# Slabs in pairs of 2 MB over six raw, three rounded and three difference slots, and experts' rows through a DRAM scratch

## Chip, cores and metric

One core of one Trainium2 chip. The metric is the device time of one execution in microseconds, the median of several runs. TensorE's matmuls are called products here, the engines are TensorE (PE), VectorE (DVE), ScalarE (ACT), GpSimd (POOL) and SyncE (SP, which only issues transfers).

## The reference

256 tokens of width 1024 go through two layers in float32. Layer 0: a causal convolution module and a dense SwiGLU of width 2752. Then one K/V projection; layer 1: attention of 16 heads in three dilated groups, and a top-2-of-8 expert SwiGLU of width 3584. The part that the change touches most is the last:

```python
logits = (h @ w_router).astype(jnp.float32)
top_val, top_idx = lax.top_k(logits, TOP_K)
gates = jax.nn.softmax(top_val, axis=-1)
combine = jnp.sum(jax.nn.one_hot(top_idx, N_EXPERTS) * gates[..., None], axis=1)
for e in range(N_EXPERTS):
    y = y + combine[:, e:e + 1] * swiglu(h, w_gate[e], w_up[e], w_down[e])
return x + y
```

## The kernel before

All weights are cut into slabs of 128 x 2048 floats (1 MB; those of the dense gate and up hold 1376 columns). 96 fixed slabs come first, in the order of use: 8 for the convolution's input (S_WIN), 4 for its output (S_WOUT), 32 for dense gate and up (S_FFN), 12 for dense down (S_DOWN), 36 for Q, K and V in two halves of 18 (S_KVQ), 4 for the attention's output (S_WO). Then every expert has 42: for each of 7 chunks of 512 columns two of gate and two of up, then 14 of down.

A product in float32 is made of three in a rounded format. ScalarE rounds a slab (`split_slot`, L834, into `w_hi`), VectorE subtracts the rounded from the raw one (L1229, into `w_lo`), and TensorE multiplies rounded activations by the rounded slab, activations' rests by the rounded slab, and rounded activations by the slab's rest (L477, L478, L482 for the fixed slabs; L754, L755, L759 for the experts'). The activations' rounding and rests are made in the same way by ScalarE and VectorE after TensorE has transposed them (L467). Raw, rounded and rest slabs have four slots each (`RING`), slab i lies in slot i modulo 4. SP loads a slab when the rest of the slab four before it has been made (`lo_done`); ScalarE rounds into a slot when the products of the slab four before are done (`slab_used`). Each engine runs a program whose order is written out by hand; `split_to(n)` says at which point ScalarE or VectorE have handled all slabs below n. So in the convolution module ScalarE calls split_to(7) ahead of the first sigmoid (L931), and VectorE split_to(7) ahead of the gated product (L1298) and split_to(8) ahead of the convolution's taps (L1311); TensorE takes three of eight channel blocks of that convolution as products with diagonal matrices (L555). At the end of dense gate and up VectorE calls split_to(S_DOWN + 2) ahead of the rests of the activations (L1367), and ScalarE split_to(S_DOWN + 2) ahead of the last silu.

In the attention the 16 bias tiles are loaded by SP (L404), each when the scores of two heads before have been added (L1437); between some of them stand slab loads of the second half's projection.

The router gives each token two experts. Per expert there is a job of 128 token rows (an expert with more than 128 tokens gets a further job; there was none in the profiled execution). A job's rows are picked out by 16 products of `h_tok` with a 0/1 matrix `pick` (`gather`, L742, 32 instructions). The expert's result y is copied by VectorE (L1553), and put back by four products with the transposed, weighted 0/1 matrix `put_t` (`scatter`, L776, 8 instructions) into four banks, which VectorE adds to x (L1557, at the end L1605). `put` is made by VectorE (L1584) and transposed by TensorE ahead of that. The jobs run in a loop of four pairs. GpSimd makes the list of jobs (L1188 to L1211), with a wait after each of its small steps.

Of the kernel before, what the change touches and what calls it, by code (L numbers as in the profile page):

```python
# [22 lines left out]
P = 128  # L23
D = 1024
SEQ = 256
# [24 lines left out]
RING = 4  # L50
# [11 lines left out]
BASE = [(S_END - s + RING - 1) // RING for s in range(RING)]  # L62
# [6 lines left out]
def host_constants():  # L69

    ident = np.eye(P, dtype=np.float32)
    before = np.triu(np.ones((P, P), np.float32), 1)
    iota = np.tile(np.arange(P, dtype=np.float32), (P, 1))
    return {"c_ident": ident, "c_before": before, "c_iota": iota}
# [92 lines left out]
def build(nc, a, out):  # L167
# [4 lines left out]
    with ExitStack() as ctx:  # L172
# [12 lines left out]
        raw = sb("raw", [P, RING, SLAB])  # L185
# [54 lines left out]
        with phase() as ph:  # L240
# [12 lines left out]
            put = sb("put", [P, NB, P], where=ph)  # L253
            put_t = sb("put_t", [P, NB, P], where=ph)
# [11 lines left out]
            rank = sb("rank", [P, NB, MAX_JOBS], where=ph)  # L266
            share = sb("share", [P, NB, MAX_JOBS], where=ph)
            over = sb("over", [P, 8, NE], where=ph)
            job_list = sb("job_list", [P, 16], i32, where=ph)
            rk_now = sb("rk_now", [P, NB], where=ph)  # L270
            sh_now = sb("sh_now", [P, NB], where=ph)


# [5 lines left out]
        hi_done = [sem(f"hi_done{s}") for s in range(RING)]  # L279
        lo_done = [sem(f"lo_done{s}") for s in range(RING)]  # L280
        slab_used = [sem(f"slab_used{s}") for s in range(RING)]
# [23 lines left out]
        pick_done, put_done, rk_sem, sh_sem = sem("pick_done"), sem("put_done"), sem("rank_taken"), sem("share_taken")  # L305
# [3 lines left out]
        put_tr, put_t_done = sem("put_tr"), sem("put_t_done")  # L309
        y_done, sc_mm, sum_done = sem("y_done"), sem("sc_mm"), sem("sum_done")  # L310
# [7 lines left out]
        def wait_slab(eng, i):  # L318

            eng.wait_ge(slab_used[i % RING], i // RING + 1)  # L320

        class Job:


            def __init__(self, j, turn, use):
                self.j, self.turn, self.use = j, turn, use

            def slot(self, q):
                return (q + 2 * self.turn) % RING

            def gate_up(self, q, c):

                s = self.slot(q)
                return s, self.use[s] + c

            def down(self, d):
                s = self.slot(d)
                return s, self.use[s] + (FE_CHUNKS + d // RING)

            def next(self):  # L340
                slabs = [sum(self.slot(q) == s for q in range(JOB_SLABS)) for s in range(RING)]
# [1283 lines left out]
```

## Time and profile before

| | before |
|---|---|
| median of 3 runs | 1742.12 us (1740.42 to 1750.40) |
| profiled execution | 1742.06 us, span 1740.2 us |
| mean granted TensorE clock | 0.981 |
| busy PE, DVE, ACT, POOL | 97%, 75%, 61%, 4% of the span |
| moved | 453 MB, mean 260 GB/s; about 350 GB/s from 760 us on |

The page cuts the span into 40 slices of 43.5 us; slices 18 to 40 are the expert stage, in which the transfers' busy share is 0.8 and more. The chain of waits is followed back from the last instruction; a timeline gives start, length, engine, line, operation, and in brackets how long the engine was idle before it and what ended that.

### The profile page before, as it was taken

How to read it: one execution, taken by the hardware profiler on the slowest of the kernel's cores; microseconds unless marked ns; L12 is line 12 of the kernel's file. 1: busy time of each engine (PE TensorE's matmuls, PEld its weight loads, DVE VectorE, ACT ScalarE, POOL GpSimd, SP SyncE). 2: the span in 40 equal slices, each digit the busy share in tenths (PEclk: the TensorE clock that was granted, in tenths of full speed). 3: DMA queues.
4: the chain of work that ended last, by engine and by line, in shares of the span. 5: the costliest groups of instructions: out<-in, count | busy, mean ns of one | idle time of the engine just before them, and what ended most of it. 6: DMA issues, size and time to landing. Idle time of an engine off the chain costs nothing.

```text
span 1740.2 us, 21675 instructions
## 1 busy us (share of the span) xinstructions
PE 1682.2 (97%) x7944; PEld 1390.1 (80%) x7944; DVE 1304.2 (75%) x1135; ACT 1057.4 (61%) x951; POOL 76.3 (4%) x135
## 2 busy tenths in 40 slices
PE   8979999999999989899999999999999999999998
PEld 5767999878767876688788788788788788788786
DVE  5894545556465656488888888888888898898897
ACT  5434444455454545377677677676776676777675
POOL 0260000000000000350000000000000000000000
PEclk9998999999889999799999999999999999999999
DMA  7112655544323524289999998999998999999896
GB/s 276 44 33 82 197 182 209 191 162 185 115 85 145 204 84 140 84 318 364 342 353 338 363 363 337 357 366 340 350 370 343 351 356 349 348 365 354 341 369 258
DMA packets 67319, 453.06 MB, mean 260 GB/s; under 512 B 8514, under 2 KB 9026, under 8 KB 16067
## 3 DMA queue, kind: packets, MB, share of 16 engines
q1 hardware_dynamic: 65506, 451.61, 69.5%
q10 hardware_dynamic: 1762, 0.77, 0.2%
q8 instruction: 33, 0.54, 0.1%
q14 instruction: 18, 0.15, 0.0%
HBM read 451.30 MB, written 1.05 MB: 260 GB/s over the span
## 4 chain that ended last, share of the span: by engine, by line
PE 92%; DVE 5%; ACT 1%; issue 1%; DMA 0%; ACTq 0%; DVEq 0%
PE acc L754 18%; PE acc L755 18%; PE acc L759 18%; PE acc L477 9%; PE acc L478 9%; PE acc L482 9%; PE tb L467 4%; DVE sb_conv_t L1311 3%; PE tb L742 2%; PE acc L670 2%; PE tb L776 2%; PE tb L694 1%; DVE sb_w_lo L1229 1%; PE tb L696 1%; PE acc L725 0%
## 5 line engine op out<-in xcount | busy, mean ns | idle before, releaser
L1229 DVE TENSOR_TENSOR sb_w_lo<-sb_raw,sb_w_hi 128x2048 fp32r<-128x2048 f32 (+2 forms) x434 | 957.0, 2231 | 171.7 <-ACT sb_w_hi L834 169.5
L834 ACT CAST sb_w_hi<-sb_raw 128x2048 fp32r<-128x2048 f32 (+2 forms) x434 | 802.4, 1870 | 281.6 <-DMA sb_raw<-in_gate_up 112.7
L754 PE MATMUL acc<-sb_w_hi,sb_xs_hi 128*128 128x512 f32 x896 | 358.0, 400 | 2.5 <-DVE sb_xs_lo L1532 2.5
L755 PE MATMUL acc<-sb_w_hi,sb_xs_lo 128*128 128x512 f32 x896 | 350.0, 391 | 0.0
L477 PE MATMUL acc<-sb_w_hi,sb_xt_hi 128*128 128x512 f32 (+1 forms) x672 | 249.7, 373 | 2.8 <-issue 1.8
L478 PE MATMUL acc<-sb_w_hi,sb_xt_lo 128*128 128x512 f32 (+1 forms) x672 | 246.9, 369 | 0.0
L759 PE MATMUL acc<-sb_w_lo,sb_xs_hi 128*128 128x512 f32 x896 | 240.0, 390 | 0.0
L754 PEld LDWEIGHTS acc<-sb_w_hi,sb_xs_hi 128*128 128x128 f32 x896 | 168.8, 188 | 38.4 <-issue 4.6
L755 PEld LDWEIGHTS acc<-sb_w_hi,sb_xs_lo 128*128 128x128 f32 x896 | 169.0, 189 | 35.4 <-issue 1.9
L759 PEld LDWEIGHTS acc<-sb_w_lo,sb_xs_hi 128*128 128x128 f32 x896 | 168.2, 188 | 35.5
L754 PE MATMUL acc<-sb_w_hi,sb_aet_hi 128*128 128x512 f32 x448 | 175.1, 391 | 0.0
L755 PE MATMUL acc<-sb_w_hi,sb_aet_lo 128*128 128x512 f32 x448 | 174.4, 389 | 0.0
L482 PE MATMUL acc<-sb_w_lo,sb_xt_hi 128*128 128x512 f32 (+1 forms) x672 | 148.6, 363 | 0.0
L477 PEld LDWEIGHTS acc<-sb_w_hi,sb_xt_hi 128*128 128x128 f32 x672 | 129.1, 192 | 23.5 <-issue 5.3
L478 PEld LDWEIGHTS acc<-sb_w_hi,sb_xt_lo 128*128 128x128 f32 x672 | 129.0, 192 | 16.6
L482 PEld LDWEIGHTS acc<-sb_w_lo,sb_xt_hi 128*128 128x128 f32 x672 | 119.6, 188 | 16.3
L759 PE MATMUL acc<-sb_w_lo,sb_aet_hi 128*128 128x512 f32 x448 | 119.8, 389 | 0.0
L759 PEld LDWEIGHTS acc<-sb_w_lo,sb_aet_hi 128*128 128x128 f32 x448 | 84.1, 188 | 17.5
L755 PEld LDWEIGHTS acc<-sb_w_hi,sb_aet_lo 128*128 128x128 f32 x448 | 84.1, 188 | 17.3
L754 PEld LDWEIGHTS acc<-sb_w_hi,sb_aet_hi 128*128 128x128 f32 x448 | 84.1, 188 | 17.3
L1140 ACT ACTIVATE sb_silu_e<-acc 128x512 f32<-128x512 f32 x56 | 33.5, 598 | 65.9 <-PE acc L759 65.8
L1311 DVE SCALAR_TENSOR_TENSOR sb_conv_t<-sb_u_t,sb_cols,sb_conv_t 128x256 f32<-128x256 f32 x150 | 61.6, 488 | 0.0
(196 smaller groups left out, 1336.6 us busy)
## 6 DMA issues: line engine op xcount, KB each, us to landing
sb_raw<-in_gate_up SPq DMA_DIRECT2D x226, 1024.0 KB, 6.7
sb_raw<-in_down SPq DMA_DIRECT2D x112, 1024.0 KB, 6.6
sb_raw<-in_fixed SPq DMA_DIRECT2D x62, 1024.0 KB, 4.8
sb_raw<-in_fixed SPq DMA_DIRECT2D x32, 688.0 KB, 4.2
sb_bias_t<-in_bias SPq DMA_DIRECT2D x16, 384.0 KB, 3.1
sb_x<-in_x SPq DMA_DIRECT2D x1, 1024.0 KB, 5.3
sb_raw<-in_fixed SPq DMA_DIRECT2D x2, 512.0 KB, 4.0
out<-sb_x SPq DMA_DIRECT2D x2, 512.0 KB, 2.6
```

The lines of the kernel that those rows point to most:

```text
L467: return nc.tensor.transpose(o, i, ident[0:n, 0:n])
L477: nc.tensor.matmul(o, xh[r, k0 + kk, tok], wh[r, kk, col], start=first and kk == 0, stop=False)
L478: nc.tensor.matmul(o, xl[r, k0 + kk, tok], wh[r, kk, col], start=False, stop=False)
L482: ins = nc.tensor.matmul(o, xh[r, k0 + kk, tok], wl[r, kk, col], start=False, stop=last and kk == k - 1)
L670: ins = nc.tensor.matmul(o, q_t[half, t, b * P:b * P + P], k_t[half, t, 0:nk], start=True, stop=True)
L742: ins = nc.tensor.matmul(tb[:, k // 4, (k % 4) * P:(k % 4) * P + P], h_tok[:, b, k * P:k * P + P], pick[:, b, :], start=b == 0, stop=b == ...
L754: nc.tensor.matmul(o, xh[:, k0 + kk, :], wh[:, kk, col], start=first and kk == 0, stop=False)
L755: nc.tensor.matmul(o, xl[:, k0 + kk, :], wh[:, kk, col], start=False, stop=False)
L759: ins = nc.tensor.matmul(o, xh[:, k0 + kk, :], wl[:, kk, col], start=False, stop=last and kk == k - 1)
L834: nc.scalar.copy(w_hi[:, s, 0:n], raw[:, s, 0:n]).then_inc(hi_done[s], 1)
L1229: V.tensor_tensor(w_lo[:, s, 0:n], raw[:, s, 0:n], w_hi[:, s, 0:n].bitcast(f32), ALU.subtract).then_inc(lo_done[s], 1)
L1311: ins = V.scalar_tensor_tensor(conv_t[:, k, :], u_t[:, k, t:t + SEQ], cols[:, k, t:t + 1], conv_t[:, k, :], ALU.mult, ALU.add)
```

## The change

- Raw slabs get six slots, rounded and rest slabs three. A load takes two slabs (2 MB), and is asked for when the rests of the pair three before are made; ScalarE rounds slab n when the products of slab n - 3 are done. Only the first pair is loaded as two. Counting semaphores replace those for each slot. A few calls of `split_to` on ScalarE and VectorE name one slab less; those in the convolution module ahead of the sigmoids, and VectorE's, stand mostly as they were.
- A job's rows come from a DRAM tensor x_slots (12 x 128 rows of 4 KB), into which GpSimd scatters every token's row twice by indirect DMA, after it has worked out the row numbers; SP loads a job's 128 rows ahead of the down slabs of the job before, and TensorE transposes them (eight transposes). Job 0 is still gathered by products. x_slots, and the part of y_slots that belongs to further jobs, are cleared by two DRAM-to-DRAM copies on SP's queue during the first half of the attention.
- A job's result is copied by ScalarE and written to y_slots. After the last job GpSimd gathers each token's two rows by four indirect DMAs, and VectorE adds them to x with their weights. Placement matrices, scatter products, and the sum on VectorE go.
- The jobs run in a loop of eight; the six further chunks of a job run in a loop of two with three written out.

```diff
-RING = 4
+RING = 3
+RAW = 2 * RING
...
-        raw = sb("raw", [P, RING, SLAB])
+        raw = sb("raw", [P, RAW, SLAB])
...
+        y_of = [y_own[:, :, :], h_t[:, :, :].rearrange("p (i k) t -> p i (k t)", i=2)]
+        x_slots = nc.dram_tensor("x_slots", (MAX_JOBS * P, D), f32).ap()
+        y_slots = nc.dram_tensor("y_slots", (MAX_JOBS * P, D), f32).ap()
...
+            def load(pair):
+                if pair >= RING:
+                    sp.wait_ge(lo_done, 2 * (pair - RING) + 2)
...
+                    sp.dma_start(raw[:, r:r + 2, 0:n], a["fixed"][i:i + 2, :, 0:n].rearrange("s p n -> p s n")).then_inc(raw_in[pair % RING], 16)
...
             for h in range(2, 8):
                 load_bias(h)
-                if h in (4, 6):
-                    load(first + RING + (h - 4) // 2)
-            for i in range(first + RING + 2, S_WO):
+            sp.dma_start(x_slots.rearrange("(j p) d -> j p d", p=P), a["c_unused"].rearrange("(j p) d -> j p d", p=P)).then_inc(slots_cleared, 16)
+            sp.dma_start(y_slots[NE * P:].rearrange("(j p) d -> j p d", p=P), a["c_unused"][NE * P:].rearrange("(j p) d -> j p d", p=P)).then_inc(slots_cleared, 16)
+            for i in range(first + RING, S_WO // 2):
                 load(i)
...
+            def load_expert_pair(slab, src):
+                sp.wait_ge(lo_done, slab.n - (RAW - 2))
+                sp.dma_start(raw[:, slab.raw:slab.raw + 2, :], src).then_inc(raw_in[slab.raw // 2], 16)
...
+                sp.wait_ge(x_sent, 16 * 2 * NB)
+                sp.wait_ge(gather_mm, job.j + 1)
+                sp.dma_start(x_slot[:, :], x_slots[bass.ds((job.j + 1) * P, P), :]).then_inc(x_slot_in, 16)
+                for d in range(0, FE_KC // 2, 2):
+                    load_expert_pair(job.down(d), a["down"][bass.ds(expert, 1), d:d + 2].rearrange("o s p n -> p (o s) n"))
...
+            def slot_transposes(job):
+                pe.wait_ge(x_slot_in, 16 * job)
+                for k in range(KC):
+                    ins = transpose(tb[:, k // 4, (k % 4) * P:(k % 4) * P + P], x_slot[:, k * P:k * P + P])
+                ins.then_inc(gather_mm, 1)
...
-                        gather(j + 1)
-                        pe.wait_ge(put_done, j + 1)
-                        for b in range(NB):
-                            ins = transpose(tb[:, 3, b * P:b * P + P], put[:, b, :])
-                        ins.then_inc(put_tr, 1)
+                        slot_transposes(j + 1)
...
-            scatter(job_loops(pe, job_products).j, last=True)
+            job_loops(pe, job_products)
...
+            def split_slot(slab, n=SLAB):
+                if isinstance(slab.n, int) and slab.n == 0:
+                    act.wait_ge(first_in, 16)
+                else:
+                    act.wait_ge(raw_in[slab.raw // 2], slab.landed)
+                if not (isinstance(slab.n, int) and slab.n < RING):
+                    act.wait_ge(slab_used, slab.n - (RING - 1))
+                nc.scalar.copy(w_hi[:, slab.ring, 0:n], raw[:, slab.raw, 0:n]).then_inc(hi_done, 1)
...
             for c in range(FF_CHUNKS):
-                split_to(S_FFN + 4 * c + 6)
+                split_to(S_FFN + 4 * c + 5)
                 wait_slab(act, S_FFN + 4 * c + 2)
...
+            def y_out(job):
+                j = job.j
+                wait_multiplied(act, job.down(FE_KC // 2 - 1))
+                act.wait_ge(y_sent, 16 * j)
+                nc.scalar.copy(y_e[:, :], acc[:, 2:4, :].rearrange("p i n -> p (i n)")).then_inc(y_done, 1)
+                act.wait_ge(y_done, j + 1)
+                nc.scalar.dma_start(y_slots[bass.ds(j * P, P), :], y_e[:, :]).then_inc(y_sent, 16)
...
                 for q in range(2):
-                    split_slot(*after.gate_up(q, 0))
+                    split_slot(after.gate_up(q, 0))
+                y_out(job)
...
+            pool.wait_ge(h_done, 1)
+            pool.wait_ge(slots_cleared, 32)
+            for b in range(NB):
+                for i in range(2):
+                    at = bass.IndirectOffsetOnAxis(ap=slot_of[:, 2 * b + i:2 * b + i + 1], axis=0)
+                    G.indirect_dma_start(x_slots, at, h_tok[:, b, :], None).then_inc(x_sent, 16)
+
+            n_over = pool.value_load(job_list[0:1, JOB_COUNT:JOB_COUNT + 1], min_val=0, max_val=3)
+            pool.wait_ge(y_sent, n_over * 16 + NE * 16)
...
+                    G.indirect_dma_start(y_of[b][:, i, :], None, y_slots, at).then_inc(y_own_in[b][i], 16)
...
-            for b in range(NB):
-                step(V.tensor_scalar(hot1[:, b, :], hot1[:, b, :], gate2[:, b, 3:4], None, ALU.mult))
+            dve.wait_ge(rt_rank, 1)
+            settle()
+            not_chosen = slot_f[:, 3, :, :]
+            step(V.tensor_scalar(not_chosen, chosen[:, :, :], -1000.0, 1000.0, ALU.mult, ALU.add))
+            settle()
+            step(V.tensor_tensor(rank[:, :, :], acc[:, 2, 0:2 * NE].rearrange("p (b e) -> p b e", b=NB), not_chosen, ALU.add))
...
+            job_loops(dve, job_rest)
             for b in range(NB):
-                dve.wait_ge(sc_mm, end.j + (1 + b))
-                V.tensor_tensor(x[:, b, :], x[:, b, :], tb[:, 2 * b:2 * b + 2, :].rearrange("p i n -> p (i n)"), ALU.add).then_inc(sum_done, 1)
+                for i in range(2):
+                    dve.wait_ge(y_own_in[b][i], 16)
+                    if i:
+                        settle()
+                    ins = V.scalar_tensor_tensor(x[:, b, :], y_of[b][:, i, :], gate2[:, b, 3 + i:4 + i], x[:, b, :], ALU.mult, ALU.add)
```

## Rows read from the trace of the kernel before

**Rows 1.** Page: busy time of each engine; shares of the chain that ended last.

```profile
PE 1682.2 (97%) x7944; PEld 1390.1 (80%) x7944; DVE 1304.2 (75%) x1135; ACT 1057.4 (61%) x951; POOL 76.3 (4%) x135
...
PE 92%; DVE 5%; ACT 1%; issue 1%; DMA 0%; ACTq 0%; DVEq 0%
```

**Rows 2.** Chain in order of time, expert stage: start us, us, what.

```profile
820.32 3.57 PE tb L742 x32
...
862.22 3.43 PE tb L776 x8
...
945.18 3.57 PE tb L742 x32
```

**Rows 3.** Timeline of weight loads, job 1: start us, us, engine, line, operation.

```profile
944.35 0.58 PEld L467 LDWEIGHTS tb<-sb_ident,sb_act_e 128*128 128x128 f32 x4
944.90 3.65 PEld L742 LDWEIGHTS tb<-sb_pick,sb_h_tok 128*128 128x128 f32 x32
948.48 0.25 PEld L467 LDWEIGHTS tb<-sb_ident,sb_put 128*128 128x128 f32 x2
```

**Rows 4.** Windows: length, busy of PE, PEld, DVE, ACT, POOL, PEclk, DMA share, GB/s.

```profile
12.00:14.00 2.00, 2.00 (x11) 2.00 (x10) 2.00 (x3) 1.97 (x5) 0.00 (x0) 1.00 1.01 426
...
914.22:918.22 4.00, 4.00 (x19) 3.31 (x18) 4.00 (x3) 2.87 (x2) 0.00 (x0) 1.00 1.00 365
...
974.22:978.22 4.00, 4.00 (x19) 3.32 (x18) 3.08 (x2) 2.04 (x2) 0.00 (x0) 1.00 0.99 414
...
730.00:1740.20 1010.20, 1004.31 (x4600) 823.74 (x4600) 874.00 (x523) 711.26 (x472) 30.18 (x52) 1.00 0.91 346
```

**Rows 5.** Page, part 6: transfer, queue, count, KB each, median us to landing.

```profile
sb_raw<-in_gate_up SPq DMA_DIRECT2D x226, 1024.0 KB, 6.7
...
out<-sb_x SPq DMA_DIRECT2D x2, 512.0 KB, 2.6
```

**Rows 6.** Timeline of ACT and DVE, convolution module.

```profile
42.65 1.02 ACT L931 ACTIVATE sb_sig<-acc 128x1024 f32<-128x1024 f32 x1 [2.17 <-PE acc L482]
...
54.58 1.91 ACT L834 CAST sb_w_hi<-sb_raw 128x2048 fp32r<-128x2048 f32 x1 [4.86 <-PE acc L482]
...
43.70 1.22 DVE L1298 TENSOR_TENSOR sb_u_tok<-acc,sb_sig 128x1024 f32<-128x1024 f32 x1 [2.21 <-ACT sb_sig L931]
...
48.58 2.29 DVE L1229 TENSOR_TENSOR sb_w_lo<-sb_raw,sb_w_hi 128x2048 fp32r<-128x2048 f32 x1 [3.65 <-ACT sb_w_hi L834]
...
71.90 1.23 DVE L1298 TENSOR_TENSOR sb_u_tok<-acc,sb_sig 128x1024 f32<-128x1024 f32 x1 [2.93 <-ACT sb_sig L931]
```

**Rows 7.** Timeline of ACT, DVE and weight loads, end of the dense gate and up.

```profile
284.94 1.56 ACT L976 CAST sb_actt_hi<-tb 128x512 fp32r<-128x512 f32 x3
...
285.55 2.08 DVE L1367 TENSOR_TENSOR sb_actt_lo<-tb,sb_actt_hi 128x256 fp32r<-128x256 f32 x6 [2.31 <-ACT sb_actt_hi L976]
...
287.49 0.96 PEld L467 LDWEIGHTS tb<-sb_ident,sb_act_ff 128*128 128x128 f32 x8
```

**Rows 8.** Timeline of DVE and PE around the first half of the attention.

```profile
503.04 0.95 DVE L1437 TENSOR_TENSOR sb_scores<-acc,sb_bias_t 128x768 f32<-128x768 f32 x1
...
514.07 0.56 DVE L1437 TENSOR_TENSOR sb_scores<-acc,sb_bias_t 128x384 f32<-128x384 f32 x1 [1.66 <-DMA sb_bias_t<-in_bias]
...
525.99 0.50 PE L477 MATMUL acc<-sb_w_hi,sb_xt_hi 128*128 128x512 f32 x1 [0.46 <-ACT sb_o_t L1071]
```

**Rows 9.** Timeline of DVE, router: first removed operation, first pick.

```profile
719.44 0.36 DVE L1509 TENSOR_SCALAR sb_hot<-sb_hot,sb_gate 128x8 f32<-128x8 f32 x2
...
720.93 0.49 DVE L1527 TENSOR_SCALAR sb_pick<-sb_iota,sb_rk_now 128x128 f32<-128x128 f32 x2
```

**Rows 10.** Timeline of POOL, job 0: one small operation beside the rounding.

```profile
732.06 2.24 POOL L1184 TENSOR_TENSOR sb_over<-sb_over 128x4 f32<-128x4 f32 x1
```

**Rows 11.** Timeline of DVE, end: first and last instruction after the last product.

```profile
1730.91 1.23 DVE L1553 COPY sb_y_e<-acc 128x1024 f32<-128x1024 f32 x1 [0.20 <-PE acc L759]
...
1735.93 1.22 DVE L1605 TENSOR_TENSOR sb_x<-sb_x,tb 128x1024 f32<-128x1024 f32 x1 [0.46 <-PE tb L776]
```

More of the change, by code:

```diff
@@ L396, in _ @@
             sp.dma_start(bout_row[0:1, :], a["conv_b_out"]).then_inc(bout_in, 16)
-            for i in range(4, S_KVQ + 18):
+            first = (S_KVQ + 18) // 2
+            for i in range(RING, first):
                 load(i)
@@ L408, in _ @@
             load_bias(1)
-            first = S_KVQ + 18
             for i in range(first, first + RING):
@@ L434, in job_loads @@
                 expert = sp.value_load(job_list[0:1, bass.ds(job.j, 1)], min_val=0, max_val=NE - 1) if further else job.j
-                for q in range(2, 4):
-                    gate_up_slab(job, expert, q, 0)
-                with sp.Fori(1, FE_CHUNKS) as c:
-                    for q in range(4):
-                        gate_up_slab(job, expert, q, c)
-                for d in range(FE_KC // 2):
-                    load_expert_slab(*job.down(d), a["down"][bass.ds(expert, 1), d:d + 1])
-                after = job.next() if not further else Job(job.j + 1, 0, job.next().use)
+                gate_up_pair(job, expert, 2, 0)
@@ new lines, in job_loads @@
+                with sp.Fori(0, 2) as i:
+                    for c in range(1, 4):
+                        for q in (0, 2):
+                            gate_up_pair(job, expert, q, c, i * 3 + c, i)
+                sp.wait_ge(x_sent, 16 * 2 * NB)
[3 more added lines that the diff above has]
+                    load_expert_pair(job.down(d), a["down"][bass.ds(expert, 1), d:d + 2].rearrange("o s p n -> p (o s) n"))
@@ L1151, in job_rounding @@
                         gather_out(j + 1)
-                        act.wait_ge(put_tr, j + 1)
-                        nc.scalar.copy(put_t[:, :, :], tb[:, 3, 0:SEQ].rearrange("p (b t) -> p b t", b=NB)).then_inc(put_t_done, 1)
-                after = job.next() if not further else Job(j + 1, 0, job.next().use)
+                after = Job(j + 1)
                 for q in range(2):
-                    split_slot(*after.gate_up(q, 0))
+                    split_slot(after.gate_up(q, 0))
+                y_out(job)
             job_loops(act, job_rounding)
@@ L1589, in job_rest @@
+                chunk(0, True)
+                with dve.Fori(0, 2) as i:
+                    for c in range(1, 4):
+                        chunk(c, False, i)
                 for d in range(FE_KC // 2):
-                    split_slot(*job.down(d))
+                    split_slot(job.down(d))
                     if d == 1:
```

329 lines of the change are left out of this document (142 added, 187 removed).

## The prediction

> **What bounds the kernel now.** I read first the busy times with the shares of the chain that ended last, then that chain in order of time, then TensorE's weight loads, and only then the feeding engines. TensorE is busy 97% of the span and holds 92% of the chain, DMA none of it [rows 1]. In the expert stage (730 us to the end) the chain shows one period again and again: from one expert's gather to the next is 945.18 - 820.32 = 124.86 us, and seven such periods agree within 0.02 us [rows 2]; the stage has 1004.31 of 1010.20 us of TensorE busy at full granted clock, at 346 GB/s [rows 4]. So here a microsecond taken off TensorE is a microsecond of time, until a feeder is late. Ahead of that stage other engines end some of the waits (subtraction of a sigmoid's result, attention, router), and there every change of order counts.
>
> One job holds 42 slabs of 12 products, 28 activation transposes (four in 944.90 - 944.35 = 0.55 us), one gather of 3.57 us, two transposes of 0.25 us and one scatter of 3.43 us [rows 2, 3]. What is left is (124.86 - 3.85 - 3.57 - 0.25 - 3.43) / 42 = 2.71 us for a slab.
>
> **The change, part by part.**
>
> (a) TensorE in the expert stage. Scatter and the two transposes of the placement go; the gather of jobs 1 to 8 becomes eight transposes of a loaded tile, 2 x 0.55 = 1.10 us. Per job 3.43 + 3.57 + 0.25 - 1.10 = 6.15 us [rows 2, 3], eight times: **-49.2 us**, all on the path. A job would take 118.7 us.
>
> (b) Is everything else fast enough for 118.7 us? The rounded ring has 3 slots instead of 4: the cast of slab n waits for the product of n-3. It is followed by 1.91 us of cast and 2.29 us of subtraction [rows 6], 4.2 us in all, while TensorE still has two slabs (5.42 us) ahead and needs the difference only after another two thirds of a slab, 1.8 us: 3 us to spare. VectorE has 42 x 2.29 = 96 us of subtractions and some 10 us of products and rounding rests per job, 106 of 118.7. ScalarE now copies the expert's result out behind the next job's first two casts; it waits for the last down slab there, and what queues behind is the cast of slab 2, done at about 0.1 + 1.2 (copy [rows 11]) + 0.4 + 1.9 = 3.6 us after that slab, while TensorE wants it at 5.4. Cost nothing; without that cover it is up to 1.2 us a job.
>
> (c) Loading. A job moves 44.04 MB of slabs and now 0.52 MB in and 0.52 MB out, 45.1 MB; in 118.7 us that is 380 GB/s against 346 now. The queues ran at 426 and 414 GB/s where loads were queued up, but at 365 in one fully busy window between [rows 4]. A pair is asked for when its predecessor three pairs back is subtracted, and wanted by the cast five slabs of TensorE minus that 4.2 us later, some 9.3 us. A slab takes 6.7 us to land now [rows 5]; 2 MB are 5.0 us at 420 GB/s plus the 2 us that a 1 MB landing has beyond its own 2.5 us and its neighbour's. I take no cost, by the rows with a backlog, as the six slots keep one. The Trainium skill's page "DMA: Bandwidth & Descriptors" (Specifications) gives about 358 GB/s as a core's limit at HBM; the 4 us at 414 exceed it, and by it a job would last 126 us and (a) would bring nothing.
>
> (d) Convolution module. ScalarE casts slabs 4 to 6 ahead of the first sigmoid, and VectorE subtracts slab 6 ahead of the gated product; the change leaves that order. With three slots slab 6 waits for slab 3, which ends as the sigmoid starts now, 42.65 [rows 6]. So the product starts at 42.65 + 1.91 + 2.29 + 0.1 = 46.95, not 43.70. Then slab 7, which VectorE must subtract before the convolution on it begins, waits for slab 4. That ends 54.58 - 43.70 = 10.88 us after the product's start, at 57.83; cast and subtraction end at 62.05, against 48.58 + 2.29 = 50.87: 11.2 us late. VectorE saves the 2.93 us that it waits for the second sigmoid [rows 6], and TensorE's taps start after the second product, so both sides of the convolution move by **+8.3 us** (ends: +3, if slab 4 runs faster after the longer gap, to +12).
>
> (e) End of the dense gate and up. VectorE subtracts the second down slab ahead of the activations' rests, and its cast now waits until ScalarE has done its three roundings, 284.94 + 1.56 = 286.50 [rows 7]. The cast ends at 288.4, the subtraction at 290.7; the rests start there, not at 285.55. TensorE's first down slab needs two of three, 2.08 x 2/3 = 1.4 us, so 292.1, not 287.49 + 0.96 = 288.45: **+3.7 us** (0 to +6). The other stages keep their covers: a 256-token slab is 5.42 us, more than cast and subtraction.
>
> (f) The clears. 6.29 and 2.10 MB go DRAM to DRAM in SP's queue behind the eighth bias tile, from about 504 us (the twelfth score addition [rows 8]). Behind them is the pair for slabs 6 and 7 of the second projection, and ScalarE's cast and TensorE behind that. TensorE wants slab 6 at 525.99 + 6 x 5.42 + 2 x 0.96 = 560.4 [rows 7, 8]; the pair must land by 558, and the clears be over by 551: 47 us of cover. 8.39 MB at 420 GB/s are 20 us, 40 if read and write count apart; no row shows such a copy. I take nothing, with the rival below. Bias tile 8 no longer stands behind a slab load: -1.66 at best [rows 8], I take **-1.0**.
>
> (g) Router: four operations on the shares and a column copy go ahead of the first pick, two stay: 720.93 - 719.44 - 0.4 [rows 9] = **-1.1 us**. GpSimd has 31 steps to the job list (before: over 80) and 36 more to the row numbers; in job 0 its steps take 30.18/52 = 0.58 us, single ones 2.24, beside VectorE's rounding [rows 4, 10]. It comes to its four scatters at about 729 + 36 x 0.66 = 753. SP waits for them before job 0's down loads, which it issues at some 796 (ten microseconds ahead of use at 730 + 7 x 11.4): 43 us for four. Cost nothing; behind that wait stand all further loads.
>
> (h) The end. After the last product (1730.71) the kernel takes 9.5 us [rows 11]. Now: copy 1.3, write of 0.5 MB 2.6 as an output tile [rows 5], 0.4 to wake GpSimd, four gathers, one scaled addition 1.2, and 3.1 for the last output. A gather has no row. Its low end is an output tile's 2.6 with 1.25 for each further one: 15 us in all, +5.5. GpSimd's nearest row is 2.24 a piece [rows 10]: 4.3 + 9.0 + 2.6 + 1.2 + 3.1 = 20.2; I take this, as address lists are more work than a small operation: **+10.5 us**. The upper end is a rival.
>
> Sum: -49.2 + 8.3 + 3.7 - 1.0 - 1.1 + 10.5 = -28.8. The profiled execution took 1742.06 (span 1740.2 and 1.9 around it), the median of the runs is 1742.12: **1713**, by the ends above 1702 to 1725.
>
> **The rivals.**
>
> Clears in the way. If the copies use only some of the 16 engines and run at half the rate, the load behind them on those engines is late. With 12 engines for the 12 outer rows and 4 for the 4, and 426/16 = 26.6 GB/s each [rows 4], the first four carry 0.52 + 0.52 MB, 39 us (still covered), 79 at half rate: the pair lands at 590 and TensorE waits 31 us: 1744. For it: no row shows 16 engines here. Against it: it needs both. The Trainium skill's "DMA: Bandwidth & Descriptors" (Why a DMA increments its semaphore by 16 and not by 1) has the engine count as the largest divisor up to 16 of the slowest dimension, here 12 and 4; no row of this kernel shows it.
>
> The feed takes over. At the 365 GB/s of the slow full window [rows 4] a job takes 123.6 us: 8 x 4.9 = 39 us given back, 1752; half of it at 372 GB/s, 1733. For it: VectorE and DMA have no 10% left. Against: more is queued now. The limit of the Trainium skill's "DMA: Bandwidth & Descriptors" named under (c) would make it 126 us a job and 1771 us; the trace's 414 and 426 GB/s speak against it.
>
> Slower: **GpSimd's indirect transfers** cost 15 us each instead of 2.2. The end grows by 4 x 12.8 = 51 us, and in job 0 the scatters end at 753 + 60 = 813, 17 us after SP needs them: 1713 + 68 = 1781. Slower than before begins at about 10 us each. For it: the 2.24 us for four numbers, and a row list for 512 KB. Against: at the end VectorE is idle.
>
> The orders of (d) and (e) cost nothing, because a cast runs ahead in some way that I missed: 1701.
>
> **How the numbers follow.** Forecast 0.60 (1702 to 1725), no loss in front 0.07, clears 0.12, feed 0.12 (1733 to 1752), GpSimd 0.09. The range 1700 to 1744 leaves out half of the feed's case and GpSimd's. A measurement of this kernel tells about 0.5% from no change, 8.7 us. Faster: 0.60 + 0.07 and a little of the feed's, 0.69; same: clears and most of the feed, 0.20; slower 0.11.
>
> **What would show it.** The period between TensorE's activation transposes of two jobs: 118.7 (a), 124 with casts idle for DMA (c). The start of VectorE's convolution, 62 against 50.9, with the casts of slabs 6 and 7 released by TensorE (d). TensorE idle some 3.7 us before the first down slab (e). Landing of the load behind the clears, before or after 558 (f). From the last product to the end 20 us (h). Most wrong would be the forecast if jobs don't shorten, or if GpSimd's transfers take many times an output tile's 2.6 us.

## The result and the profile after

The changed kernel takes **1732.29 us**, median of ten runs (1726.84 to 1733.82), against 1742.10 for the kernel before beside it; the ratio is 0.994, with a 95% interval of 0.9923 to 0.9958. That is 9.8 us faster where 29 were forecast, with the time inside the range (1700 to 1744). The profiled execution took 1732.42 us, of which 1730.5 are its span, against 1742.06 and 1740.2 before; its mean granted clock is 0.964, and 0.963 to 0.970 in all ten runs. The difference of the spans, -9.7 us, is what has to be explained.

The page after, busy time and shares of the chain, answers to [rows 1]:

```profile
PE 1648.0 (95%) x7664; PEld 1360.8 (79%) x7664; DVE 1268.6 (73%) x1065; ACT 1074.0 (62%) x958; POOL 79.4 (5%) x125
...
PE 85%; DVE 7%; ACT 3%; issue 2%; DMA 2%; ACTq 0%; POOLq 0%; POOL 0%; SPq 0%; DVEq 0%
```

TensorE lost 34 us of busy time, not 49, and its share of the chain fell from 92% to 85%: VectorE, ScalarE and DMA now stand in it with 12%, before with 6%.

The chain after in order of time (start us, us, what), from one job's end to the next, and its end; it answers to [rows 2] and [rows 11]:

```profile
840.71 1.31 PE tb L474 x12
878.20 1.92 ACT sb_w_hi L833
880.14 2.30 DVE sb_w_lo L1265
882.49 1.19 PE acc L771 x4
960.13 1.31 PE tb L474 x12
...
1676.33 1.31 PE tb L474 x12
1711.61 4.01 DMA y_slots<-sb_y_e
1719.06 5.70 DMA sb_h_t<-y_slots,sb_slot_of
```

The twelve transposes (four of activations, eight of the loaded tile) come every 119.42 us, the seven periods to 1676.33 on average every (1676.33 - 840.71) / 7 = 119.37; before it was 124.86. In every job from the second on the chain leaves TensorE once, for ScalarE's cast of slab 2, VectorE's difference and the last third of that slab's products.

To find where the time went I took the same event in both traces at the borders of the stages and subtracted. The start of each in the two spans, the difference, and what the stage that ends there added:

| event | before | after | after - before | stage adds | predicted |
|---|---|---|---|---|---|
| first gated product of the dense gate and up | 180.68 | 191.28 | +10.60 | convolution **+10.6** | +8.3 |
| end of last product, projection half 0 | 461.86 | 476.09 | +14.23 | gate and up to down **+3.6** | +3.7 |
| first slab product behind attention half 0 | 525.99 | 541.53 | +15.54 | **+1.3** | -1.0 |
| end of last product, projection half 1 | 629.70 | 645.21 | +15.51 | clears **0.0** | 0 |
| first slab product behind attention half 1 | 683.28 | 708.99 | +25.71 | **+10.2** | 0 |
| first product of an expert | 730.20 | 753.78 | +23.58 | output projection, router **-2.1** | -1.1 |
| last products of the last expert | 1729.73 | 1709.25 | -20.48 | jobs **-44.1** | -49.2 |
| end of the span | 1740.2 | 1730.5 | -9.7 | end **+10.8** | +10.5 |

The largest miss is a stage that the change doesn't touch. Attention half 1 ran through the same instructions in both kernels, and TensorE's waits in it agree within 0.4 us each, but its granted clock was another. Windows of TensorE (length, busy with count, granted clock, DMA share, GB/s), first the kernel before, a window of its half 0 and then half 1, which begins at 629.70:

```profile
470.00:480.00 10.00, 10.00 (x31) 0.50 0.26 79
...
640.00:650.00 10.00, 10.00 (x61) 1.00 0.22 73
650.00:660.00 10.00, 8.20 (x46) 1.00 0.27 80
```

then the changed kernel, half 1 from 645.21:

```profile
650.00:660.00 10.00, 8.95 (x27) 0.50 0.25 79
660.00:670.00 10.00, 10.00 (x44) 0.76 0.13 40
670.00:680.00 10.00, 8.19 (x35) 0.76 0.15 41
```

Before, half 1 has the full clock, 2.4 GHz, in every window, while half 0 already met the lower level, 1.2 GHz; after, the first whole window of half 1 is at the lower level and gets 27 instructions done instead of 46 to 61. The pause ahead of the first score product, while ScalarE copies the values, is the same: 1.56 us before and 1.59 after.

Timelines of ScalarE, VectorE and TensorE after, in the convolution module (start us, us, engine, line, what, and in brackets the idle time and what ended it); they answer to [rows 6]:

```profile
42.58 1.90 ACT L833 CAST sb_w_hi<-sb_raw 128x2048 fp32r<-128x2048 f32 x1 [3.53 <-PE acc L488]
44.50 1.28 ACT L930 ACT_TABLE_LOAD   x1
45.79 1.02 ACT L930 ACTIVATE sb_sig<-acc 128x1024 f32<-128x1024 f32 x1
...
60.66 1.91 ACT L833 CAST sb_w_hi<-sb_raw 128x2048 fp32r<-128x2048 f32 x1 [9.34 <-PE acc L488]
...
46.85 1.22 DVE L1334 TENSOR_TENSOR sb_u_tok<-acc,sb_sig 128x1024 f32<-128x1024 f32 x1
62.60 2.29 DVE L1265 TENSOR_TENSOR sb_w_lo<-sb_raw,sb_w_hi 128x2048 fp32r<-128x2048 f32 x1 [14.53 <-ACT sb_w_hi L833]
64.81 0.73 DVE L1344 TENSOR_SCALAR sb_conv_t<-sb_u_t,sb_cols 128x256 f32<-128x256 f32 x2
...
48.73 1.97 PE L474 MATMUL tb<-sb_ident,sb_u_tok 128*128 128x128 f32 x8
```

Slab 6's cast stands ahead of the sigmoid and the gated product starts at 46.85 (predicted 46.95). Two ways end there together: VectorE's difference, which the prediction reckoned with, and the sigmoid, which stands behind the cast and a table load of 1.28 us and ends at 46.81. But slab 4 then ends some 60.6 instead of 57.83: behind the longer gap TensorE's eight transposes took 1.97 us, where eight take 1.10 at full clock [rows 3]. VectorE waits 14.53 us for the cast of slab 7, and the convolution starts at 64.81.

The end of gate and up, timelines of VectorE and TensorE, which answer to [rows 7]:

```profile
298.93 2.29 DVE L1265 TENSOR_TENSOR sb_w_lo<-sb_raw,sb_w_hi 128x2048 fp32r<-128x2048 f32 x1 [5.09 <-ACT sb_w_hi L833]
301.14 2.07 DVE L1403 TENSOR_TENSOR sb_actt_lo<-tb,sb_actt_hi 128x256 fp32r<-128x256 f32 x6
...
302.03 0.63 PE L474 MATMUL tb<-sb_ident,sb_act_ff 128*128 128x128 f32 x4 [3.19 <-DVE sb_actt_lo L1403]
```

The rests stand behind the second down slab's difference, and TensorE waits 3.19 us for them.

ScalarE between two jobs, a stretch that no earlier row shows:

```profile
874.82 1.02 ACT L1135 COPY sb_y_e<-acc 128x1024 f32<-128x1024 f32 x1 [0.89 <-PE acc L771]
876.00 0.37 ACTq L1137 DMA_DIRECT2D y_slots<-sb_y_e  x1
876.91 1.28 ACT L833 ACT_TABLE_LOAD   x1 [1.08 <-issue]
878.20 3.71 ACT L833 CAST sb_w_hi<-sb_raw 128x2048 fp32r<-128x2048 f32 x2
881.94 1.28 ACT L1148 ACT_TABLE_LOAD   x1
```

Between the result's copy and the cast of slab 2 lie the write's issue, a pause and a load of an activation table; a second load stands ahead of silu. Eight passes of the job loop have sixteen such loads; the kernel before, with four passes over two jobs, had eight.

### The profile page after: what moved, and what is told of

Its sections match the earlier page's. It is cut to its first block, busy times and chain, and to the rows that moved or that the text cites. A ratio compares the mean times of both kernels' runs of the same rounds, so it can differ in the third digit from the quotient of the medians.

```text
span 1730.5 us, 20603 instructions
## 1 busy us (share of the span) xinstructions
PE 1648.0 (95%) x7664; PEld 1360.8 (79%) x7664; DVE 1268.6 (73%) x1065; ACT 1074.0 (62%) x958; POOL 79.4 (5%) x125
## 4 chain that ended last, share of the span: by engine, by line
PE 85%; DVE 7%; ACT 3%; issue 2%; DMA 2%; ACTq 0%; POOLq 0%; POOL 0%; SPq 0%; DVEq 0%
PE acc L771 17%; PE acc L766 16%; PE acc L767 16%; PE acc L483 9%; PE acc L484 9%; PE acc L488 9%; PE tb L474 5%; DVE sb_conv_t L1347 4%; PE acc L676 2%; DVE sb_w_lo L1265 2%; ACT sb_w_hi L833 2%; PE tb L700 1%; DMA sb_raw<-in_gate_up 1%; PE tb L702 1%; ACT sb_y_e L1135 0%
## 5 line engine op out<-in xcount | busy, mean ns | idle before, releaser
L676 PE MATMUL acc<-sb_k_t,sb_q_t 64*128 64x128 f32 (+1 forms) x192 | 48.7, 410 | 10.0 <-DVE sb_scores L1473 6.9
## 6 DMA issues: line engine op xcount, KB each, us to landing
sb_x_slot<-x_slots SPq DMA_DIRECT2D x8, 512.0 KB, 10.2
```

The source lines that it names most:

```text
L676: ins = nc.tensor.matmul(o, q_t[half, t, b * P:b * P + P], k_t[half, t, 0:nk], start=True, stop=True)
```

## The experiments

**The order mended.** ScalarE's cast of slab 6 goes behind the sigmoid, VectorE's differences behind the gated product and into the convolution, and at the last chunk of gate and up one slab later.

```diff
-                split_to(4 * c + 7)
+                split_to(4 * c + 6)
                 wait_slab(act, S_WIN + 4 * c + 3)
                 nc.scalar.activation(sig[:, :, :], acc[:, 2:4, :], ACT.Sigmoid).then_inc(glu_sig, 1)
+                split_to(4 * c + 7)
...
-            split_to(7)
-            glu(0)
-            split_to(8)
+            split_to(6)
+            glu(0)
+            split_to(7)
...
+                    if glu_at and t == 9:
+                        split_to(8)
...
-                split_to(S_FFN + 4 * c + 6)
+                split_to(S_FFN + 4 * c + (5 if c == FF_CHUNKS - 1 else 6))
```

> The changed kernel with its order mended where three rounded slots broke it: ScalarE casts slab 6 (and 10) behind the sigmoid instead of ahead of it, VectorE takes its difference behind the first gated product and that of slab 7 at the tenth tap of the convolution, and at the last chunk of the dense gate and up it makes the activations' rests ahead of the second down slab's difference. Theory (the order is what costs): the first gated product starts near 43.7 us again instead of 48, the row rest at the end of the convolution near 118 instead of 129, and the 5.2 us between the end of gate and up and the down product go as well: about -16 us at the first score product, which then starts near 462. For the second half of the attention (63.8 us from the last projection product to the next slab product in the changed kernel, 53.6 in the one before) two theories part here: if the granted clock in it hangs on when it falls, its length changes as the stage comes 16 us earlier (53 to 56, total about 1706); if something in the change itself makes it longer, it stays at 63 to 65 and the total is about 1716. Rival to the order: the loss in front is the half clock of TensorE there, which stays: less than 5 us of the 16 come back.

Measured: 1709.1 us, ratio to before 0.9799 (0.9765 to 0.9832). Timelines of VectorE in the two places:

```profile
43.44 1.23 DVE L1335 TENSOR_TENSOR sb_u_tok<-acc,sb_sig 128x1024 f32<-128x1024 f32 x1 [2.21 <-ACT sb_sig L930]
47.44 0.73 DVE L1347 TENSOR_SCALAR sb_conv_t<-sb_u_t,sb_cols 128x256 f32<-128x256 f32 x2
...
285.30 2.08 DVE L1406 TENSOR_TENSOR sb_actt_lo<-tb,sb_actt_hi 128x256 fp32r<-128x256 f32 x6 [2.31 <-ACT sb_actt_hi L977]
```

The convolution starts at 47.44 instead of 64.81, the rests at 285.30 as before [rows 7], and the first score product stands at 463.05 instead of 477.54. So the order cost 14.5 us up to there, all of what was lost in front. And attention half 1, which now begins at 629.36, took 53.58 us from the last projection product to the next slab product, to the hundredth what the kernel before took (53.58 from 629.70), against 63.78 in the changed kernel. Against the changed kernel the span is 22.9 us shorter: 14.5 are the order, 1.4 half 0 and 10.2 half 1, less 1.7 in the router's stretch, 1.2 in the jobs and 0.3 at the end.

**The moment of the attention.** Is it the moment or the mended order? Two kernels, with DELAY at 72 and at 146, push the stage back and leave the mended order as it is.

```diff
                 pe.wait_ge(at_o, 4 * (half + 1))
+                if half == 0:
+                    for _ in range(DELAY):
+                        transpose(tb[:, 0, 0:P], ident[:, :])
```

> The mended order, with 72 transposes of the identity (some 8 us at full clock) on TensorE ahead of the second projection half, 100 us of full work before the second attention half. Nothing else differs from the mended order, whose second attention half took 53.6 us, all of it at full granted clock. Theory (the clock granted to that half hangs on the moment at which it begins): its length changes, by 3 to 10 us, with windows of half clock in it, though work, waits and neighbours are the same; the stage then starts at about 637. Rival (the length belongs to the kernel's order of loads or to what was mended): it stays at 53.6.

> The mended order with 146 transposes, some 16 us, ahead of the second projection half, so that the second attention half begins where it did in the changed kernel (last projection product at about 645) instead of at 629. Theory (its granted clock hangs on the moment): 62 to 65 us instead of 53.6, with half clock in the windows behind the start, as in the changed kernel. Rival (the delay of 8 us made 59.6 by chance, or the order of gate and up matters): 53 to 58.

Measured in one run each, 1718.92 and 1731.46 us in all; from the last projection product to the next slab product 59.62 us where the half begins at 636.18, and 63.82 where it begins at 645.15. Windows of TensorE with the delay of 16 us, which place by place are those of the changed kernel above (0.50, 0.76, 0.76 there):

```profile
650.00:660.00 10.00, 8.95 (x28) 0.50 0.26 79
660.00:670.00 10.00, 10.00 (x46) 0.78 0.14 42
670.00:680.00 10.00, 8.19 (x34) 0.73 0.14 39
```

The mended kernel without delay, in the same view:

```profile
640.00:650.00 10.00, 9.87 (x60) 1.00 0.19 63
650.00:660.00 10.00, 8.33 (x46) 1.00 0.25 79
```

Same kernel, same work in the stage, a hundred microseconds of full TensorE work ahead of it in each case: only the moment differs, and the half takes 53.6, 59.6 or 63.8 us. That settles the 10.2 us: the lower clock made them, and the change caused it only by arriving 15.5 us later. The Trainium skill, "TensorE: Matmul & The Clock Gate" (What's actually happening), says that the gate's watch on the engine runs freely and isn't started by a kernel, so that the same work can meet a change of clock at different points; the three lengths agree with it.

**The pause filled.** If the clock falls in the pause ahead of the first score product, work in it should hold it; FILL is 10.

```diff
                 pe.wait_ge(pr_t, 6 * (half + 1))
+                for _ in range(FILL):
+                    transpose(tb[:, 0, 0:P], ident[:, :])
```

> The changed kernel with ten transposes of the identity on TensorE (into a bank that is free) between the last projection product and the first score product of each half of the attention, where TensorE has nothing to do for 1.5 us. Theory (a granted clock of half its speed makes the second half 10 us longer, and the pause ahead of it is where the clock falls): the granted clock stays at 1.0 in both halves, the second takes 53 to 55 us from the last projection product to the next slab product instead of 63.8, the first 55 to 60 instead of 65.4, total -10 to -18 us. Rival 1 (the clock hangs on the light work of the whole stage): it falls some microseconds later all the same, lengths within 3 us of 63.8 and 65.4. Rival 2 (bias tiles or the other engines make the stage long): the clock rises and the length stays.

> The mended order with the ten transposes ahead of both attention halves. With the pause filled the changed kernel's second half took 56.6 us instead of 63.8 and its first 65.4 as before, and fell to half clock later. Theory (the moment decides, and the filled pause only moves or spares one fall): the first half changes little (62 to 66 us from the last projection product to the next slab product, 64.1 in the mended order), the second may lose its full clock again (53 to 60), the total is 1705 to 1715. Rival (a pause is what makes the clock fall): both halves at 53 to 57 us, total about 1700.

On the changed kernel: 1726.64 us (ratio 0.9903, 0.9869 to 0.9938). Half 1, from 642.61, took 56.62 us instead of 63.78, half 0 65.38 as ever. The clock held in 640 to 660 and fell in 660 to 680 all the same:

```profile
640.00:650.00 10.00, 8.92 (x55) 1.00 0.12 39
650.00:660.00 10.00, 9.63 (x55) 1.00 0.25 80
660.00:670.00 10.00, 8.20 (x37) 0.78 0.13 41
```

On the mended kernel the same ten transposes changed nothing that can be told: 1709.22 us, half 0 64.06, half 1 53.43. So a filled pause spares one fall where one lies there, and no more. Half 0 kept its half clock with this pause filled, but that decides little: its clock falls within a second pause, of 2.27 us, which the transposes leave (in the mended kernel with them it falls at 466.62, and that pause ends at 467.5). That pauses alone don't decide is shown by half 1: its pauses are 1.56 to 1.59 us ahead of the scores and at most 1.81 later in the mended kernel and in both delayed ones, and its length is 53.6, 59.6 or 63.8 us.

**Rows through DRAM alone.** The experts' rows as in the changed kernel, the loading, the slots, the order and the loop of the kernel before:

```diff
-RING = 3
-RAW = 2 * RING
+RING = 4
+RAW = RING
...
-                sp.wait_ge(lo_done, slab.n - (RAW - 2))
-                sp.dma_start(raw[:, slab.raw:slab.raw + 2, :], src).then_inc(raw_in[slab.raw // 2], 16)
+                sp.wait_ge(lo_done, slab.n - (RING - 1))
+                sp.dma_start(raw[:, slab.raw, :], src).then_inc(raw_in[slab.raw], 16)
...
-            with eng.Fori(0, NE) as j:
-                body(Job(j))
+            with eng.Fori(0, NE // 2) as i:
+                body(Job(i * 2, 0))
+                body(Job(i * 2 + 1, 1))
```

> The experts' rows through DRAM as in the changed kernel, but with the loading of the kernel before: single slabs of 1 MB, four raw, four rounded and four difference slots, the old order in convolution and gate and up, and a job loop of two jobs a pass. Theory A (the pairs are not needed for a job of 118.7 us): the period is 118.7 to 119.4, the convolution and gate and up take what they took before, the total is about 1742 - 48 (jobs) + 11.5 (end) - 2 (router) = 1703, or 1713 if the second half of the attention runs at half clock. Theory B (four single slots leave no backlog: from the difference of a slab to the cast four slabs later there are 4 x 2.71 - 4.2 = 6.6 us, a slab lands in 6.7): casts wait for DMA in the jobs, the period is 121 us or more, total 1720 or more.

Measured: 1740.57 us, ratio 0.999 (0.997 to 1.0011): by itself the part that shortens TensorE's work brings nothing. Theory B held. From the first expert product to the end of the last, the jobs take 989.5 us instead of 1000.6, and from there to the end of the span it is 20.8 us instead of 9.4, which takes the gain back. The transposes of the loaded tile on TensorE, one line for each of three jobs:

```profile
817.25 1.04 PE L476 MATMUL tb<-sb_ident,sb_x_slot 128*128 128x128 f32 x8
...
940.87 1.04 PE L476 MATMUL tb<-sb_ident,sb_x_slot 128*128 128x128 f32 x8
...
1066.75 1.04 PE L476 MATMUL tb<-sb_ident,sb_x_slot 128*128 128x128 f32 x8
```

and the shares of the chain that ended last, which answer to [rows 1]:

```profile
PE 45%; DMA 26%; DVE 16%; ACT 8%; issue 4%; ACTq 0%; SPq 0%; DVEq 0%; POOL 0%; POOLq 0%
```

DMA, nearly all of it loads of slabs, holds 26% of this chain, and VectorE and ScalarE, mostly with the differences and casts behind them, another 24%; before, TensorE held 92% and DMA nothing. From 900 to 1660 us ScalarE's casts wait 177.8 us for loads, and TensorE is busy for 742 of the 760 us. The waits of the casts alone would prove little: in the kernel before they come to 136.8 us in the same stretch, and TensorE is busy all through it.

The periods alternate between 121.5 to 123.6 and 125.8 to 126.1 us; the longer ones contain the return of the pass, of which more below. The loading moves 364 GB/s from 900 to 1660 us and slabs of 1 MB land in 7.0 us; with pairs it moves 378. At 364 GB/s the 45.1 MB of a job take 123.9 us, which is the measured period said in another way. This is the prediction's rival of the feed, in the one part that the change had taken care of. Whether the six slots or the transfers of 2 MB lift it wasn't tried apart, nor was the new loading without the new rows.

**Between two jobs.** Three kernels. The job loop of two jobs a pass in the changed kernel; then, both with the mended order, the result's copy on VectorE with GpSimd issuing the write, and the eight jobs written out without a loop. The loop with two jobs a pass and, behind the dots, the jobs written out:

```diff
-            with eng.Fori(0, NE) as j:
-                body(Job(j))
+            with eng.Fori(0, NE // 2) as i:
+                body(Job(i * 2))
+                body(Job(i * 2 + 1))
...
+            for j in range(NE):
+                body(Job(j))
```

The copy on VectorE, first ScalarE's part, then VectorE's and GpSimd's:

```diff
                     split_slot(after.gate_up(q, 0))
-                y_out(job)
...
-                for q in range(2):
-                    split_slot(after.gate_up(q, 0))
+                split_slot(after.gate_up(0, 0))
+                wait_multiplied(dve, job.down(FE_KC // 2 - 1))
+                dve.wait_ge(y_sent, 16 * j)
+                V.tensor_copy(y_e[:, :], acc[:, 2:4, :].rearrange("p i n -> p (i n)")).then_inc(y_done, 1)
+                split_slot(after.gate_up(1, 0))
...
+                pool.wait_ge(y_done, job.j + 1)
+                G.dma_start(y_slots[bass.ds(job.j * P, P), :], y_e[:, :]).then_inc(y_sent, 16)
```

> The changed kernel with the job loop of four passes over two jobs each (as the kernel before had it) instead of eight passes over one. Theory (the 0.67 us a job over 118.7 come from ScalarE's two activation table loads of 1.28 us, which stand once in each pass, ahead of the cast of slab 2 and ahead of silu): the period is 118.7 us at every second boundary and 119.4 at the others, eight table loads in the jobs instead of sixteen, in sum -2.7 us. Rival (three rounded slots or the loading are too slow at the boundary): every period stays at 119.4 however many table loads there are.

> The mended order, and besides the copy of an expert's result moves from ScalarE to VectorE (between the differences of the next job's slabs 0 and 1) and the issue of its write to GpSimd's queue, inside a loop of its own there. The job loop keeps eight passes. In the changed kernel ScalarE has the copy (1.02 us), the write's issue (0.4), a pause of 1.04 that ends with nothing that the trace names, and a table load (1.28) between the last down slab's product and the cast of slab 2. Theory (this row of work makes slab 2 late by 0.8 us a job): the period falls from 119.38 to 118.5, eight times -0.9, total 1709 - 7 + 1 at the end (GpSimd issues the write) = 1703. Rival (the pass's return itself costs, on ScalarE's table load or TensorE's instruction supply): the period stays above 119.

> The mended order, with the eight jobs written out one after the other on every engine instead of a loop of eight passes; the copy of the result stays with ScalarE. Theory (the return of the pass costs: ScalarE's pause and its two table loads, as inside a pass of two jobs, where the period was 118.51): all periods 118.5, no table loads in the jobs after the first silu, total 1709 - 7 = 1702. Rival (copy and issue make slab 2 late without the table load too): 119.0 or more. Second rival (a longer program waits for its instructions, as TensorE did for 1.88 us at the return of a pass of two jobs): single waits of TensorE put down to issue, periods of 119 to 121.

Two jobs a pass: 1735.41 us in one run. The transposes of three jobs in a row:

```profile
840.70 1.04 PE L475 MATMUL tb<-sb_ident,sb_x_slot 128*128 128x128 f32 x8
...
959.26 1.04 PE L475 MATMUL tb<-sb_ident,sb_x_slot 128*128 128x128 f32 x8
...
1082.34 1.04 PE L475 MATMUL tb<-sb_ident,sb_x_slot 128*128 128x128 f32 x8
```

Inside a pass the period is 118.56, a little below the 118.7 predicted; across the return of the pass it is 123.08, and 121.2 at the later ones. The table loads fell to eight, but both theories had missed a cost: at the return TensorE's weight loads waited for nothing that the trace names (the waits of PEld, 900 to 1670 us):

```profile
PEld acc L768 <- issue: 5.9, 3, 2.3
PEld acc L767 <- issue: 3.1, 3, 1.2
```

9.0 us in three returns, where the loop over single jobs shows no such wait. So the return of a pass costs more when the pass holds two jobs; why TensorE waits there stays open.

Written out: 1707.1 us (0.9798, 0.9751 to 0.9846), the periods 118.51 from the second on. ScalarE at a border of two jobs:

```profile
1088.10 1.02 ACT L1136 COPY sb_y_e<-acc 128x1024 f32<-128x1024 f32 x1 [0.75 <-PE acc L771]
1089.14 0.34 ACTq L1138 DMA_DIRECT2D y_slots<-sb_y_e  x1
1089.58 3.72 ACT L833 CAST sb_w_hi<-sb_raw 128x2048 fp32r<-128x2048 f32 x2 [0.47 <-ACT sb_y_e L1136]
```

Copy and issue are still there, and slab 2's cast follows 1.48 us after the copy's start instead of 3.38; without pause and table load it is in time. From the first product of an expert (730.00) to the end of the last (1680.59) it takes 950.6 us, the kernel before 730.20 to 1730.80, 1000.6: -50.0, the -49.2 of the prediction. Its four executions took 1701.86, 1702.23, 1711.97 and 1712.76 us at a mean granted clock of 0.975, 0.976, 0.968 and 0.969; the first is the one with a trace. So executions of one and the same kernel differ in their clock too, by about as much time as half 1 grew; in which stage the longer two lost it, no trace shows.

Copy on VectorE: 1703.3 us (0.9777, 0.9736 to 0.9817). All sixteen table loads are back, yet four of seven periods are 118.5 to 118.6, the others 119.0 to 119.9. In the three longer ones ScalarE waits 2.2 to 2.6 us for a load just ahead of its table load, in the four others 0.7 to 1.8. Taking either away, the return or the copy, makes slab 2 early enough in most jobs: the loss in the changed kernel takes both together.

**All three together**, the mended order, the copy on VectorE and the jobs written out:

> The mended order, the copy of the result on VectorE with its write issued by GpSimd, and the eight jobs written out. With the loop each of the two edits by itself brought most periods to 118.5; TensorE's own work allows no less, so the second adds little. Theory: all periods at 118.5 but for single late loads (up to 1 us), total 1700 to 1706, or 3 more where the second attention half meets half clock. Rival (VectorE's copy and a period of 118.5 leave the loading no backlog, the late loads are what sets the end now): several periods of 119 to 120, total 1704 to 1709.

1701.8 us, median of six runs, ratio 0.9785 (0.9749 to 0.982), no better than either by itself within the intervals. Four periods are 118.5 to 118.7, three 118.9 to 119.9, and the chain passes loads that were late:

```profile
1065.19 11.13 DMA sb_raw<-in_down
1078.29 4.51 DVE sb_w_lo L1261 x2
1083.01 11.65 DMA sb_raw<-in_gate_up
```

A pair of 2 MB lands in 9.9 us at the median in this kernel; here two took over 11, and the period that they stand in is 119.9 us long. Attention half 1 began at 624.77 in this run and took 56.74 us.

## Why the prediction came out as it did

The steps, in the order in which the prediction has them.

- **(a) TensorE's work, -49.2: right.** The kernel with the jobs written out gives it back as -50.0.
- **(b) "Cost nothing": wrong**, by 5.1 us of the jobs' sum, or by 956.5 - 950.6 = 5.9 against the jobs written out. The estimate of 3.6 us from the last down slab to slab 2's cast counted copy, issue and cast (1.2, 0.4, 1.9) and came out below the 5.4 that cover it. It left out what ScalarE does when the pass returns, 1.08 us of pause and a table load of 1.28: the cast ended at 880.12, 5.3 us after the copy's start, when the cover was used up, and the difference at 882.44, for which TensorE waited. The cover was also taken too large: with the prediction's own 1.8 us until the difference is needed and 2.3 for making it, the cast has 5.4 + 1.8 - 2.3 = 4.9 us. The bound named there, 1.2 us a job without cover, held: it was 119.37 - 118.51 = 0.86.
- **(c) Loading, no cost: right in the outcome, with a term that was off.** A pair lands after 9.7 us at the median, not some 7, which is more than the 9.3 it was given; all the same the jobs written out keep a period of 118.51 six times in a row, while with single slots the feed holds a job at 121.5 to 123.6 us. Where copy and loop are both mended, loads of over 11 us do reach the chain. By the bandwidth that the Trainium skill, "DMA: Bandwidth & Descriptors" (Specifications), gives as a core's limit at HBM, about 358 GB/s, a job would last an estimated 126 us at least; 378 GB/s over 760 us decide against it here.
- **(d) Convolution, +8.3: the mechanism right, the size short by 2.3.** The term that was mis-sized is the end of slab 4: 10.88 us after the product's start in [rows 6], some 13.7 here, as TensorE was at half clock behind the longer gap. The prediction had reckoned with a slab 4 that runs faster after the gap, and took that for its lower end; it ran slower.
- **(e) Gate and up, +3.7: right**, +3.6; TensorE's wait for the rests is 3.19 us.
- **(f) Clears at nothing: right.** Both are issued by 521 us and land after 24.1 and 28.5, by 549; projection half 1 keeps its distance (+15.54 and +15.51). The rival of the clears and its 12 and 4 engines is out. **The gain of 1.0 us on a bias tile: wrong.** The wait for it is gone, but half 0 with the mended order, at the same moment as before, takes 64.07 us against 64.13: other waits took its place, and TensorE's pauses of over 0.3 us add up to 9.0 us in both.
- **Attention half 1, no term at all: the step that failed.** The prediction took the stage as it stood and moved it, at nothing and without a reason. It grew by 10.2 us by being moved, the largest single error, and half 0 of the kernel before, with its 0.50, could have shown that such a stage needn't keep its clock. How much it would grow couldn't be read from that row.
- **(g) Router, -1.1: -2.1**, the sign right, the size not. The clock is in it too: TensorE's router products took 4.52 us after and 5.87 before. In the mended kernel, whose clock from 700 to 735 us is that of the kernel before (0.71), the stretch is 46.45 us instead of 46.92, only 0.5 shorter. GpSimd was no hindrance: its four scatters began 777.65 - 753.78 = 23.9 us after the first expert product, forecast 753 - 730 = 23, and took 0.95 to 2.95 us each.
- **(h) The end, +10.5: right in sum by luck, +10.8 with other terms.** GpSimd issues the four gathers every 1.27 us with 0.94 to 0.99 of work each, not 2.24; the write takes 4.0 instead of 2.6, GpSimd starts 0.9 us behind it instead of 0.4, and a gather lands 4.2 to 5.8 us after its issue. The rival with 15 us for each is out.

So -28.8 became -9.7 by +10.2 (half 1), +5.1 (b), +2.3 (d), +2.3 (half 0: no bias gain, and clock), and -0.8 in the rest: 19.1. The ends of the forecast weren't added up rightly either: the bounds given with (d) to (h) make 1699 and 1719, or 1729 with 1.2 us a job for (b), not 1702 and 1725. With the mended order alone the kernel comes to 1709.1, where the prediction's rival without (d) and (e) said 1701; of the 8 between, (b) is 6.3, as its expert products take 957.7 us from the first to the end of the last instead of 1000.6 - 49.2 = 951.4.

## What to carry to other kernels

A ring with one slot less turns every hand-written order that ran one slab ahead into a wait on TensorE: go through each such place and move the cast behind whatever waits for the same slab. A gain on TensorE needs a feed that can follow: here the rows without the new loading brought 0.1%, and the new loading alone wasn't tried. And a stage with light TensorE work, like half 1 here, need not have a fixed length: moved by some microseconds it can meet another clock, and gain or lose more than the edit itself.

## What the runs showed of the hardware that was not expected

- The granted clock of an unchanged stretch hangs on the moment at which it begins. Attention half 1 took 56.7 us where it began at 624 to 628 (three kernels), 53.4 to 53.6 at 629 to 630 (four), 59.6 at 636 and 63.8 at 643 to 645 (three), in kernels that otherwise differ; with its first pause filled, 56.6 at 643. The moment in the span is not all of it, as the jobs written out ran at a mean clock of 0.975 and 0.976 in two executions and 0.968 and 0.969 in two.
- The return of a long loop pass costs time: 1.02 to 1.08 us of pause and 1.28 of table load on ScalarE in the changed kernel, up to 2.3 us in one wait of TensorE's weight loads where a pass held two jobs; none where the jobs were written out.
- GpSimd's indirect transfers of 128 rows are cheap to issue: 0.94 to 0.99 us for the gathers at the end, where VectorE is idle, and up to 2.95 for the scatters in job 0, most of which start while VectorE subtracts. A gather lands 4.2 to 5.8 us after its issue, which the end waits for, and a scatter after 12 to 15 us.
- Copies from DRAM to DRAM of 8.4 MB, with loads of slabs behind them in the same queue, landed in 28.5 us and held nothing up.
